# The MLP's down projection in 32 half slices, one token tile each, woven with attention

## The chip, the cores and the metric

The kernel runs on the 8 cores of one Trainium2 chip (two dies of four cores), each core on its own 2 of the 16 sequences, with no exchange between them. The metric is the time of the slowest core on the device, in microseconds (us).

## The reference, cut to what matters

One decoder layer over x (16 sequences of 2048 tokens, width 1024, float32): a mixing part, then an MLP.

```python
u = rms_norm(h, norm_pre_mix); proj = u @ w_in          # 1024 -> 2632
# attention: an indexer scores all keys of each query, the top 256 causal keys stay,
# softmax over these with a relative bias (8 heads of 64, 2 key/value heads)
attn = sparse_attention(q, k, v, qi, layer_norm(ki), wi, rel_bias)
ssd = ssd_mixer(z, xbc, dt, ...)                        # Mamba-2, chunks of 128 tokens
mix = concatenate([attn, ssd]) @ w_out
h = h + rms_norm(mix, norm_post_mix)
f = rms_norm(h, norm_pre_mlp) @ w_mlp_up                # 1024 -> 4096
f = square(relu(f)) @ w_mlp_down                        # 4096 -> 1024
h = h + rms_norm(f, norm_post_mlp)
```

## The kernel before, in words

A core works in 16 pairs of token tiles (pair p: 2 tiles of 128 tokens; pairs 0 to 7 are the first sequence, 8 to 15 the second). Each pair goes through stages, and each stage is cut into numbered steps (`cut`):

- A, AN: norm of x, input projection of the pair (L565, L628).
- I: scores of the indexer, 128 queries against all keys so far. TensorE makes them (L651), ScalarE takes the relu (L999), VectorE sums the four index heads (L1269).
- T: VectorE alone finds each query's threshold by 26 bisections (L1302 counts, L1305 to L1311 are the small steps between) and writes the mask `negm` (L1323). Pairs 0 and 8 have no bisection, since they have at most 256 keys.
- AT: attention. Step j makes the scores of one key tile in banks 0 and 1 of `al` (L673, then the mask by L676 and for the nearest two tiles the bias by L680); ScalarE takes the exponential of both banks (L1012); the values of step j-1 are added in banks 2 and 3 (L692). The scores of step j+1 wait until the exponential of step j has read the banks. A pair at place q in its sequence has 4q + 5 steps, from 5 to 33.
- S, X: the state-space mixer; X has 20 steps, 10 for each tile, on TensorE, ScalarE and GpSimd in turn.
- O, O2: output projection (L818), residual, norm and transposes.
- U: MLP up in 16 slices (L840); ScalarE relu (L1159), GpSimd square (L1479).
- D: MLP down (L853) in 16 slices. Slice k takes one weight block of 512 input rows (four chunks `f4`) and 512 output columns, and does both tiles a = 0, 1 of the pair, 4 matmuls of 128x512 each. The sums stay in bank 2a + nh of `be` over 8 slices.
- F: final norm and residual, output.

All engines walk one list, `order`, written before the run, and each takes its own part of every step; each engine keeps strictly to the list. Round p of the list mixes three pairs. For 1 <= p <= 15 it is: I of pair p woven with U of pair p-2 and the first half of X of pair p-1; T of pair p; AT of pair p-1 woven with D of pair p-2 (`both`), the first half of that woven with the second half of X, the second with AN and SN; F of pair p-2; then S, O and A. VectorE has only I and T. In round 16, AT of pair 15 is woven with all of U and D of pair 14 and X of pair 15; round 17 has U, D and F of pair 15 alone. So in round 8 the attention steps are those of pair 7 (33) and the slices those of pair 6; in round 9 they are 5 and 16. `weave(a, b)` spreads the shorter list evenly in the longer.

The weights of U, D, O and A come in blocks of 512 KB (`wblk`) into a ring of 5 buffers. SyncE issues the loads in the list's order (L1606), four blocks ahead of the one in use, each after the block five before it was used up (for D the semaphore `p_dn`, one count for each slice). SyncE also loads x for stage AN (L1582), and waits there until the norm of the tile before (ScalarE, L916) is done.

Of the kernel before, what the change touches and what calls it, by code (L numbers as in the profile page):

```python
# [27 lines left out]
BLK_IN, BLK_OUT, BLK_UP, BLK_DN, N_BLK = 0, 11, 15, 31, 47  # L28
# [113 lines left out]
def build(nseq=2, nt=16):  # L142
# [281 lines left out]
    def cut(stage, p, n):  # L424
        return [(stage, p, k) for k in range(n)] if 0 <= p < NP else []
# [42 lines left out]
    for p in range(NP + 2):  # L468
        at = len(order)
        pa = p + 1 if p + 1 < NP and not first(p + 1) else -1  # L470
        up, dn = cut("U", p - 2, 16), cut("D", p - 2, 16)
        if first(p) or p >= NP:
            order += weave(s_AT(p - 1), weave(up, s_X(p - 1, 0, 10)) + weave(dn[0:8], s_X(p - 1, 10, 19))
                           + cut("AN", p, 2) + dn[8:16])
            order += cut("F", p - 2, 1) + s_third(-1, p - 1, p if p < NP else -1)
            order += s_I(p) + cut("T", p, 1) + cut("AN", pa, 2) + cut("SN", p, 1) + s_third(p, -1, pa)
        else:
            order += weave(weave(s_I(p), up), s_X(p - 1, 0, 10)) + cut("T", p, 1)
            both = weave(s_AT(p - 1), dn)
            h = len(both) // 2  # L480
            order += weave(both[0:h], s_X(p - 1, 10, 19))
            order += weave(both[h:], cut("AN", pa, 2) + cut("SN", p, 1))
            order += cut("F", p - 2, 1) + s_third(p, p - 1, pa)

        if p == 0:
            order[at:] = start(order[at:])
        elif p == 1:
            n = order.index(("T", 1, 0))
            order[at:n] = weave(order[at:n], cut("W", 0, NW + 3)[14:])
            n = order.index(("T", 1, 0))  # L490
            m = order.index(("S", 1, 0))
            order[n + 1:m] = weave(order[n + 1:m], cut("C", 0, 18))
# [4 lines left out]
    for st, p, k in order:  # L497
        if st == "U":
            blocks.append((BLK_UP + k, p_up, 16 * p + k + 1))
        elif st == "D":  # L500
            blocks.append((BLK_DN + 2 * (k % 8) + k // 8, p_dn, 16 * p + k + 1))
        elif st == "O" and k < 4:
            blocks.append((BLK_OUT + k, p_mix, 4 * p + k + 1))
        elif st == "A" and k in (2, 3):
# [30 lines left out]
    def tensor(e):  # L535
# [17 lines left out]
        def setup():  # L553
            pe.wait_ge(d_const, 96)
            for h in range(8):
                pe.wait_ge(v_lhs, h + 1)
                e.matmul(out=(ab(h) if h < 4 else bb(h - 4))[:, 0:384], lhsT=lhs_h[h], rhs=csetup[0:32, CS_OH:CS_OH + 384],
                         start=True, stop=True).then_inc(p_R, 1)
            pe.wait_ge(v_setup, 1)

        def fm(bank, col, w, c0):

# [280 lines left out]
            b_free[k % 2] = (a_r32, 16 * p + k + 1)  # L843

        def stage_D(p, k):
            fg, nh = k % 8, k // 8
            w = weights().rearrange("p (a b) -> p a b", a=4)
            pe.wait_ge(o_aT, 16 * p + 2 * fg + 2)
            for a in range(2):
                if fg == 0:  # L850
                    pe.wait_ge(*b_free[2 * a + nh])
                for f4 in range(4):
                    mm = e.matmul(out=bb(2 * a + nh), lhsT=aT[:, 4 * fg + f4, a * 128:(a + 1) * 128],  # L853
                                  rhs=w[:, f4, :], start=(fg == 0 and f4 == 0), stop=(fg == 7 and f4 == 3))
                b_free[2 * a + nh] = (a_tmpf, 2 * p + a + 1)
            mm.then_inc(p_dn, 1)

        setup()
        meet(1)
# [655 lines left out]
    def sync(e):  # L1515
# [104 lines left out]

        fill()
        for st, p, k in order:
            if st in ("U", "D") or (st == "O" and k < 4) or (st == "A" and k >= 2):
                taken += 1
                fill()
            if st == "W":
# [73 lines left out]
```

## Time and profile before

| what | value |
|---|---|
| time, median of 3 runs | 2896.64 us (2891.55, 2896.64, 2935.21) |
| time of the profiled execution | 2886.81 us |
| its span on the slowest core (core 1) | 2885.3 us |
| spans of the eight cores | 2867.4 to 2885.3 us |
| mean granted TensorE clock | 0.902 to 0.908 |
| TensorE, VectorE, ScalarE, GpSimd busy | 77%, 66%, 54%, 40% |

The span runs from the first to the last instruction of a core; the time of the execution has 1.5 us more around it. Busy shares are means over the span, and the stages differ much. A granted clock of 1.00 is 2.4 GHz and 0.50 is 1.2 GHz; values between are mixes over time. L numbers are lines of the kernel. Matmul ends are modelled, so starts are the safer reading.

### The profile page before, as it was taken

The page shows a single profiled execution, that of the slowest core. Times are in us where ns is not written, and L with a number is a line of the kernel's source. Part 1 is how long each engine was busy: PE and PEld are TensorE (multiplying, and loading weights), DVE is VectorE, ACT ScalarE, POOL GpSimd, SP SyncE. Part 2 cuts the span into 40 slices and gives each one's busy share as a digit, 9 for nine tenths or more (in the row PEclk, how much of TensorE's full clock was granted, in tenths as well). Part 3 has the DMA queues.
Part 4 walks back from the last instruction along what each step waited for, and adds up shares of the span by engine and source line. Part 5 has one row for each costly group of instructions (what it writes and reads, how often), then busy time and mean ns, then how long its engine had stood idle before and what let it go on. Part 6 is the DMA issues. An engine that isn't in the chain of part 4 may idle for free.

```text
span 2885.3 us, 46660 instructions; the slowest of 8 cores (2867.4 to 2885.3 us)
## 1 busy us (share of the span) xinstructions
PE 2220.3 (77%) x14629; PEld 1362.1 (47%) x14629; DVE 1903.9 (66%) x3147; ACT 1546.7 (54%) x2771; POOL 1150.2 (40%) x916
## 2 busy tenths in 40 slices
PE   1553788978788887878878798989788787882967
PEld 0331546464554635436346465556463634531525
DVE  1128275878889999998005466687989999998000
ACT  3234456565665656555555555566566555543541
POOL 1015344445372513615236363636262433612533
PEclk9875899999898998989989899999999999996989
DMA  9889965555454535436346656565463534421446
GB/s 287 277 272 190 204 217 191 197 187 183 164 169 161 183 117 176 139 127 204 108 140 197 212 176 212 176 212 176 169 196 133 195 120 161 146 95 66 139 153 212
DMA packets 159634, 507.61 MB, mean 176 GB/s; under 512 B 15521, under 2 KB 45217, under 8 KB 156322
## 3 DMA queue, kind: packets, MB, share of 16 engines
q1 hardware_dynamic: 148354, 489.42, 51.9%
q0 software_dynamic: 11040, 15.21, 3.4%
q8 instruction: 124, 2.03, 0.3%
q14 instruction: 116, 0.95, 0.1%
HBM read 480.45 MB, written 42.99 MB: 181 GB/s over the span
## 4 chain that ended last, share of the span: by engine, by line
DVE 34%; PE 32%; ACT 11%; issue 9%; DMA 6%; POOL 4%; SPq 2%; DVEq 1%; ACTq 0%; POOLq 0%
DVE arena L1302 21%; PE be L853 8%; DVE arena L1269 6%; PE be L840 6%; PE be L565 5%; PE be L818 3%; PE al L676 2%; DVE arena L1309 2%; DMA arena<-wblk 2%; DMA arena<-x 2%; DVE arena L1305 2%; PE al L692 2%; DVE arena L1311 1%; PE al L673 1%; SPq L1606 1%
## 5 line engine op out<-in xcount | busy, mean ns | idle before, releaser
L1302 DVE TENSOR_SCALAR_CACHE_REDUCE arena<-arena 128x384 int8<-128x384 f32 (+6 forms) x728 | 1045.6, 1473 | 0.8 <-issue 0.8
L1269 DVE SCALAR_TENSOR_TENSOR arena<-arena 128x512 f32<-128x512 f32 (+3 forms) x320 | 363.6, 1145 | 361.5 <-ACT arena L999 338.2
L840 PE MATMUL be<-arena 128*128 128x256 bf16 x4096 | 497.7, 280 | 14.1 <-ACT arena L1159 6.6
L853 PE MATMUL be<-arena 128*128 128x512 bf16 x2048 | 489.7, 387 | 5.5 <-DMA arena<-wblk 5.0
L1012 ACT ACTIVATE arena<-al 128x1024 bf16<-128x1024 f32 x272 | 278.0, 1022 | 375.8 <-PE al L676 243.4
L1479 POOL TENSOR_TENSOR arena<-arena 128x512 bf16<-128x512 f32 x256 | 309.9, 1217 | 386.8 <-ACT arena L1159 386.2
L840 PEld LDWEIGHTS be<-arena 128*128 128x128 bf16 x4096 | 400.4, 100 | 94.6 <-issue 37.6
L565 PE MATMUL be<-arena 128*128 128x256 bf16 x2048 | 272.7, 300 | 108.7 <-ACT arena L1132 89.7
L853 PEld LDWEIGHTS be<-arena 128*128 128x128 bf16 x2048 | 204.2, 100 | 253.2 <-issue 28.5
L565 PEld LDWEIGHTS be<-arena 128*128 128x128 bf16 x2048 | 218.8, 108 | 164.1 <-issue 117.2
L1159 ACT ACTIVATE arena<-be 128x512 f32<-128x512 f32 x256 | 152.6, 597 | 179.2 <-PE be L840 164.1
L673 PE MATMUL al<-arena 64*128 64x512 bf16 x544 | 109.5, 396 | 149.4 <-ACT arena L1012 116.7
L1462 POOL TENSOR_TENSOR arena<-arena 128x512 bf16<-128x512 f32 x32 | 40.6, 1269 | 407.9 <-ACT arena L1021 407.9
L1309 DVE TENSOR_TENSOR arena<-arena 128x2 f32<-128x2 f32 x364 | 144.4, 397 | 65.1 <-DVE arena L1305 65.1
L999 ACT ACTIVATE arena<-al 128x1024 f32<-128x1024 f32 (+3 forms) x160 | 143.5, 898 | 80.4 <-DVE arena L1269 79.8
L692 PE MATMUL al<-arena 128*128 128x512 bf16 x544 | 169.3, 394 | 3.3 <-ACT arena L1012 3.3
L676 PE MATMUL al<-arena 128*128 128x512 bf16 x544 | 171.2, 397 | 0.0
L673 PEld LDWEIGHTS al<-arena 64*128 64x128 bf16 x544 | 28.8, 93 | 255.4 <-issue 254.5
L1305 DVE SCALAR_TENSOR_TENSOR arena<-arena 128x2 f32<-128x2 f32 x364 | 118.6, 326 | 39.6 <-DVE arena L1302 1.8
L818 PE MATMUL be<-arena 128*128 128x512 bf16 x512 | 128.8, 415 | 6.0 <-ACT arena L1107 5.9
L1311 DVE TENSOR_TENSOR arena<-arena 128x2 f32<-128x2 f32 x364 | 106.3, 292 | 39.8 <-DVE arena L1309 2.4
L1470 POOL TENSOR_TENSOR arena<-arena 128x1024 f32<-128x1024 f32 x32 | 75.1, 2346 | 143.0 <-ACT arena L1132 143.0
(183 smaller groups left out, 3190.1 us busy)
## 6 DMA issues: line engine op xcount, KB each, us to landing
arena<-wblk SPq DMA_DIRECT2D x752, 512.0 KB, 4.6
arena<-x SPq DMA_DIRECT2D x64, 512.0 KB, 4.8
arena<-w_up SPq DMA_DIRECT2D x16, 1024.0 KB, 12.1
out<-arena SPq DMA_DIRECT2D x32, 512.0 KB, 3.0
arena<-w_in SPq DMA_DIRECT2D x8, 1408.0 KB, 14.5
wblk<-arena SPq DMA_DIRECT2D x16, 512.0 KB, 12.3
wblk<-w_down POOLq DMA_DIRECT2D x16, 512.0 KB, 50.0
wblk<-arena POOLq DMA_DIRECT2D x8, 704.0 KB, 14.2
```

Of the source, the lines that this page charges most:

```text
L565: mm = e.matmul(out=bb(bank)[:, col:col + 256], lhsT=wv[:, kc, c0:c0 + 128], rhs=uT[:, kc, :], start=(kc == 0), stop=(kc == 7))
L676: mm = e.matmul(out=ab(g), lhsT=negm[:, a, j * 128:(j + 1) * 128], rhs=I4, start=False, stop=(i - j > 1))
L692: mm = e.matmul(out=ab(2 + g), lhsT=v1[:, tile_at(j - 1), 64 * g:64 * g + 128], rhs=E_sb[n % 2][:, g, :], start=(j == 1), stop=(j == i + 1))
L818: mm = e.matmul(out=bb(2 * a + nh), lhsT=mixT[:, 4 * cg + c4, a * 128:(a + 1) * 128], rhs=w[:, c4, :], start=(cg == 0 and c4 == 0), stop=( ...
L840: mm = e.matmul(out=bb(k % 2)[:, f * 256:(f + 1) * 256], lhsT=wv[:, kc, f * 128:(f + 1) * 128], rhs=hnT[:, kc, :], start=(kc == 0), stop=( ...
L853: mm = e.matmul(out=bb(2 * a + nh), lhsT=aT[:, 4 * fg + f4, a * 128:(a + 1) * 128], rhs=w[:, f4, :], start=(fg == 0 and f4 == 0), stop=(fg ...
L1012: e.activation(out=flat(E_sb[n % 2]), in_=ab(0, 2), func=AF.Exp, scale=0.125).then_inc(a_E, 1)
L1269: e.scalar_tensor_tensor(out=Sc, in0=rr[n % 2][:, half, 0:wd], scalar=wI[p % 2][:, a, h:h + 1], in1=pert[:, c:c + wd] if h == 0 else Sc, o ...
L1302: e.tensor_scalar(out=junk8[:, a, 0:n], in0=S2[:, a, 0:n], scalar1=thr[:, a:a + 1], scalar2=None, op0=ALU.is_ge, op1=ALU.add, accum_out=cn ...
L1305: e.scalar_tensor_tensor(out=uw, in0=cnt, scalar=float(topk) - 0.5, in1=wtab[:, :, k], op0=ALU.is_ge, op1=ALU.mult).then_inc(v_uw, 1)
L1309: e.tensor_tensor(out=thr, in0=uw, in1=thp, op=ALU.add).then_inc(v_th, 1)
L1479: e.tensor_tensor(out=aT[:, 2 * k:2 * k + 2, :].rearrange("p a b -> p (a b)"), in0=r32[k % 2], in1=r32[k % 2], op=ALU.mult).then_inc(o_aT, 1)
```

## The change

D is cut into 32 steps where it had 16. Step k now does one tile, a = k % 2, of slice k // 2: four matmuls where there were eight. The even step takes the next weight block, the odd one uses the same buffer again (`last_weights`), and `p_dn` is counted once for each block, after the odd step. SyncE's list and the waits for blocks are kept to one for each two steps. As `weave` spreads a list by its length, the 32 half slices fall in finer alternation with the steps of AT, X, AN and SN; in round 16 the balance of the weave shifts too, since D now has 32 of the entries: 13 steps of AT stand in the part with U and 20 in the part with D, before 17 and 16. The matmuls, their operands and the banks are as before.

```diff
-        up, dn = cut("U", p - 2, 16), cut("D", p - 2, 16)
+        up, dn = cut("U", p - 2, 16), cut("D", p - 2, 32)
         if first(p) or p >= NP:
-            order += weave(s_AT(p - 1), weave(up, s_X(p - 1, 0, 10)) + weave(dn[0:8], s_X(p - 1, 10, 19))
-                           + cut("AN", p, 2) + dn[8:16])
+            order += weave(s_AT(p - 1), weave(up, s_X(p - 1, 0, 10)) + weave(dn[0:16], s_X(p - 1, 10, 19))
+                           + cut("AN", p, 2) + dn[16:32])
...
-        elif st == "D":
-            blocks.append((BLK_DN + 2 * (k % 8) + k // 8, p_dn, 16 * p + k + 1))
+        elif st == "D" and k % 2 == 0:
+            blocks.append((BLK_DN + 2 * (k // 2 % 8) + k // 16, p_dn, 16 * p + k // 2 + 1))
...
+        def last_weights():
+            return ring[(taken[0] - 1) % N_RING]
...
         def stage_D(p, k):
-            fg, nh = k % 8, k // 8
-            w = weights().rearrange("p (a b) -> p a b", a=4)
+            fg, nh, a = k // 2 % 8, k // 16, k % 2
+            w = (weights() if a == 0 else last_weights()).rearrange("p (a b) -> p a b", a=4)
             pe.wait_ge(o_aT, 16 * p + 2 * fg + 2)
-            for a in range(2):
-                if fg == 0:
-                    pe.wait_ge(*b_free[2 * a + nh])
-                for f4 in range(4):
-                    mm = e.matmul(out=bb(2 * a + nh), lhsT=aT[:, 4 * fg + f4, a * 128:(a + 1) * 128],
-                                  rhs=w[:, f4, :], start=(fg == 0 and f4 == 0), stop=(fg == 7 and f4 == 3))
-                b_free[2 * a + nh] = (a_tmpf, 2 * p + a + 1)
-            mm.then_inc(p_dn, 1)
+            if fg == 0:
+                pe.wait_ge(*b_free[2 * a + nh])
+            for f4 in range(4):
+                mm = e.matmul(out=bb(2 * a + nh), lhsT=aT[:, 4 * fg + f4, a * 128:(a + 1) * 128],
+                              rhs=w[:, f4, :], start=(fg == 0 and f4 == 0), stop=(fg == 7 and f4 == 3))
+            b_free[2 * a + nh] = (a_tmpf, 2 * p + a + 1)
+            if a == 1:
+                mm.then_inc(p_dn, 1)
...
-            if st in ("U", "D") or (st == "O" and k < 4) or (st == "A" and k >= 2):
+            if st == "U" or (st == "D" and k % 2 == 0) or (st == "O" and k < 4) or (st == "A" and k >= 2):
```

## Rows read from the trace of the kernel before

**Rows 1.** Page, busy time and the span in 40 slices (tenths busy).

```profile
PE 2220.3 (77%) x14629; PEld 1362.1 (47%) x14629; DVE 1903.9 (66%) x3147; ACT 1546.7 (54%) x2771; POOL 1150.2 (40%) x916
...
PE   1553788978788887878878798989788787882967
...
DVE  1128275878889999998005466687989999998000
```

**Rows 2.** Page, shares of the chain that ended last, by engine and by line.

```profile
DVE 34%; PE 32%; ACT 11%; issue 9%; DMA 6%; POOL 4%; SPq 2%; DVEq 1%; ACTq 0%; POOLq 0%
DVE arena L1302 21%; PE be L853 8%; DVE arena L1269 6%; PE be L840 6%; PE be L565 5%; PE be L818 3%; PE al L676 2%; DVE arena L1309 2%; DMA arena<-wblk 2%; DMA arena<-x 2%; DVE arena L1305 2%; PE al L692 2%; DVE arena L1311 1%; PE al L673 1%; SPq L1606 1%
```

**Rows 3.** Waits of TensorE in rounds 2, 7, 8, 9, 16: total us, times, longest.

```profile
PE al L673 <- ACT arena L1012: 4.0, 2, 3.7
...
PE al L673 <- ACT arena L1012: 14.6, 13, 2.8
...
PE al L673 <- ACT arena L1012: 16.3, 16, 2.8
...
PE be L853 <- DMA arena<-wblk: 5.0, 1, 5.0
...
PE al L673 <- ACT arena L1012: 3.7, 5, 0.9
```

**Rows 4.** Timeline of TensorE, round 8: start, us, what, idle before and releaser.

```profile
1418.44 0.61 PE L673 MATMUL al<-arena 64*128 64x512 bf16 x2 [2.78 <-ACT arena L1012]
...
1443.31 0.39 PE L673 MATMUL al<-arena 64*128 64x512 bf16 x2
...
1444.07 0.59 PE L692 MATMUL al<-arena 128*128 128x512 bf16 x2
1445.56 0.39 PE L673 MATMUL al<-arena 64*128 64x512 bf16 x2 [0.89 <-ACT arena L1012]
...
1446.32 0.59 PE L692 MATMUL al<-arena 128*128 128x512 bf16 x2
1446.75 1.89 PE L853 MATMUL be<-arena 128*128 128x512 bf16 x8
1448.58 0.39 PE L673 MATMUL al<-arena 64*128 64x512 bf16 x2
```

**Rows 5.** Timeline of all engines, round 8: one score step and its exponential.

```profile
1387.17 0.39 PE L673 MATMUL al<-arena 64*128 64x512 bf16 x2 [0.89 <-ACT arena L1012]
...
1388.25 1.02 ACT L1012 ACTIVATE arena<-al 128x1024 bf16<-128x1024 f32 x1 [1.23 <-PE al L676]
```

**Rows 6.** Timeline of VectorE: first scoring work of rounds 7, 9 and 13.

```profile
1148.06 2.46 DVE L1269 SCALAR_TENSOR_TENSOR arena<-arena 128x512 f32<-128x512 f32 x3
...
1524.45 1.34 DVE L1269 SCALAR_TENSOR_TENSOR arena<-arena 128x384 f32<-128x384 f32 x2 [63.01 <-ACT arena L999]
...
2109.93 1.62 DVE L1269 SCALAR_TENSOR_TENSOR arena<-arena 128x512 f32<-128x512 f32 x2 [0.69 <-ACT arena L999]
```

**Rows 7.** Timeline of TensorE, start of round 16.

```profile
2665.65 0.61 PE L673 MATMUL al<-arena 64*128 64x512 bf16 x2 [32.66 <-DVE arena L1323]
```

**Rows 8.** Round 9: SyncE's queue, TensorE; round 8: SyncE's wait (total us, times, longest).

```profile
1571.15 3.77 SPq L1606 DMA_DIRECT2D arena<-wblk  x3
...
1586.32 0.85 SPq L1606 DMA_DIRECT2D arena<-wblk  x2
...
1593.21 3.57 PE L853 MATMUL be<-arena 128*128 128x512 bf16 x8 [4.96 <-DMA arena<-wblk]
...
SPq L125 <- ACT arena L916: 24.2, 2, 14.4
```

**Rows 9.** Page, costliest groups: the bisection's small step.

```profile
L1309 DVE TENSOR_TENSOR arena<-arena 128x2 f32<-128x2 f32 x364 | 144.4, 397 | 65.1 <-DVE arena L1305 65.1
```

**Rows 10.** Windows: us, then busy us of PE, PEld, DVE, ACT, POOL; PEclk; DMA.

```profile
790.00:826.00 36.00, 34.49 (x302) 27.02 (x302) 28.47 (x23) 24.43 (x46) 31.23 (x23) 1.00 0.72 228
1368.00:1464.00 96.00, 78.83 (x372) 31.16 (x370) 0.43 (x2) 47.86 (x70) 15.59 (x16) 0.95 0.29 99
```

## The prediction

> **What bounds the kernel now.** I read the page first. Over the span TensorE is busy 77% and VectorE 66%, so neither bounds everything; the slices say where each does [rows 1]. VectorE is full (8 or 9 tenths) in slices 10 to 19 and again in 29 to 37, and at 0 in slices 20, 21 and 38 to 40, where TensorE is at 6 to 9. The chain that ended last is shared in the same way, 34% VectorE, 32% TensorE, and its largest line is the bisection of stage T (L1302, 21%); the down projection (L853) has 8%, the score matmuls (L676, L673) 2% and 1% [rows 2]. So the kernel has two limits in turn, and what the change is worth depends on the round it works in.
>
> Which limit holds in a round is read where VectorE starts on the scoring of the next round. In round 9 it had been idle for 63.01 us: TensorE sets the pace there. In round 13 the idle time is 0.69 us, a tie. In round 7 there is none: VectorE went from the end of the bisection straight into the new scores, and whatever TensorE gained was spent waiting [rows 6]. The bisection grows with the position in the sequence, and so I count rounds 2 to 4 and 8 to 12 and the stretch after the last bisection (round 16, where TensorE waited 32.66 us for the last mask [rows 7]) as TensorE's, and rounds 5 to 7 and 13 to 15 as VectorE's.
>
> Then I ask what TensorE loses in the woven stretch. It waits at the first score matmul (L673) for the exponential of the step before (L1012), since both use banks 0 and 1 of `al`. These waits grow with the number of attention steps: 4.0 us in round 2 (9 steps), 14.6 us in round 7 (29), 16.3 us in round 8 (33), but only 3.7 us in round 16, where 16 slices of the up projection are woven in too [rows 3]. Where there are at most 16 steps each already has a slice beside it. Only from round 5 on are there steps with nothing beside them.
>
> **What one step costs.** A step without a slice, from one L673 to the next in round 8, takes 1445.56 - 1443.31 = 2.25 us, of which 0.89 us is idle. A step with a whole slice takes 1448.58 - 1445.56 = 3.02 us and has no idle time [rows 4]. The 2.25 us are a chain: the exponential starts 1.08 us after the step's L673 and runs 1.02 us, and the next L673 follows [rows 5]. So the work of a bare step is 2.25 - 0.89 = 1.36 us. A whole slice (8 matmuls) adds 3.02 - 1.36 = 1.66 us, or 1.83 us by the starts of L853 and the next L673 [rows 4]; a half slice adds 0.83 to 0.92 us. A step with a half slice then has 2.19 to 2.28 us of work against a chain of 2.25 us. It takes 2.25 to 2.28 us, and the wait is almost exactly filled.
>
> **The change part by part.**
> Removed and added instructions: none. The 128 matmuls of a pair's down projection, their weight loads, the waits and the one increment for each weight block stay; the second half slice takes the block that the first took. I cost the two calls for one at nothing.
>
> Round 8, before 33 steps and 16 slices: 16 steps of 3.02 us and 17 of 2.25 us. After, 32 halves stand beside 33 steps, which all go at 2.25 to 2.28 us. A pair of steps falls from 5.27 to 4.50 to 4.56 us, by 0.71 to 0.77 us. Three of the 16 slices I leave out: they stand where ScalarE is late for another reason (the change from one tile to the next, 2.78 us before the L673 at 1418.44 [rows 4], and the norms of stage AN). 13 x 0.71 to 0.77 = 9.2 to 10.0 us; I take **9.5 us**. The ends are 0 and the whole 16.3 us of waits [rows 3]. VectorE is idle then (63.01 us [rows 6]), so the gain is not given back in this round.
>
> Rounds 9 to 12 and 2 to 4: 5 to 17 steps for 32 halves. What is left of waits there (4.0 us in round 2 [rows 3]) is ScalarE being late in one or two places, and the amount of down projection ahead of them stays within a half slice of what it was. I take **0**, between -3 (half of the waits filled in some of them) and +3 (a slice less ahead of the late exponential, 0.83 us in each of four).
>
> Round 9 also has a wait for weights of 5.0 us [rows 3]. SyncE issued three blocks from 1571.15 us, then stood behind the load of the next x, which waits for the norm of the one before, until 1586.32 us; the block landed and TensorE went on at 1593.21 us, its next 8 matmuls taking 3.57 us instead of 1.89 us [rows 8, 4]. In the new order one exponential stands ahead of a late step of stage X on ScalarE (its L1012 takes 1.02 us [rows 5]), so that norm comes about 1 us earlier: **-1 us**, between -6 and +2.
>
> Rounds 5 to 7 and 13 to 15: the steps shrink as in round 8 (up to 14.6 us of waits in round 7 [rows 3]), but what is late next is VectorE's bisection, so **0** reaches the end. TensorE, ScalarE and GpSimd come to the next round's up projection some us earlier, and a few of GpSimd's products then run under the end of the bisection. Its small steps show 397 ns in the mean [rows 9] and are longer where GpSimd works; I allow **+1 us**, bounds -3 and +3.
>
> Round 16: the weave is over both up and down parts, so 13 steps now stand with the 16 up slices and 20 with the 32 halves; before it was 17 and 16. No step is left bare, and 3.7 us of waits [rows 3] should mostly go: **-3 us**, between -3.7 and +3, the latter if stage X, in a shorter up part, is late through GpSimd.
>
> Sum: -9.5 + 0 - 1 + 1 - 3 = **-12.5 us**, and the shift of round 8 passes through rounds 9 to 16, because VectorE's work there starts from TensorE's.
>
> The profiled execution took 2886.81 us, the three timed ones 2891.55, 2896.64 and 2935.21 us. I set the last aside and take 2892 us, the mean of the other two and the profiled one, as the level: 2892 - 12.5 = 2879 us (against the profiled execution alone, 2874 us; against the median, 2884 us).
>
> **The rivals.**
> *VectorE takes it back.* If round 8's gain met a VectorE already at its limit in round 9, or if the halves ran no denser (work of 2.28 us and stage X's matmuls beside them above the chain), -3 us would be left: 2889 us. For it: round 13 is a tie. Against it: 63.01 us of idle time in round 9 [rows 6]. Chance 0.18.
> *Weights late: slower.* SyncE stands behind stage AN for up to 14.4 us, in round 8 as well [rows 8], with four blocks ahead. If the finer weave lets TensorE reach the fifth block before SyncE gets past, the wait of round 9 appears in rounds 2, 3, 10 and 11 too: 4.96 us and 3.57 - 1.89 = 1.68 us of slow matmuls behind it, 4 x 6.6 = 27 us, less the 12.5: 2906 us. It decides once four blocks and the steps between are used up in less than SyncE's wait. In round 8 they last 4 x 4.5 = 18 us, over 14.4. Chance 0.08.
> *More comes free.* In round 8 the granted clock was 0.95, at 1.00 in the dense stretch 790 to 826 us [rows 10]; if the filled waits hold it up, in several rounds, and VectorE's rounds give a little, 12 us more: 2867 us. Against it: an L673 right after a wait of 0.89 us runs at 2.4 GHz (0.39 us), only the one after 2.78 us at 1.2 GHz (0.61 us) [rows 4]. Chance 0.12.
> *A denser TensorE is slowed.* If the granted clock fell with density, from the 0.95 of round 8's stretch to 0.90, its 78.83 busy us [rows 10] would grow by 78.83 x (0.95/0.90 - 1) = 4.4 us, and no woven stretch of the other eight TensorE rounds is longer, save the last: at most some 9 x 4.4 = 40 us, half of it 20 us: 2899 us. Against it, 34.49 busy us of 36 went at a granted 1.00, which is 2.4 GHz [rows 10], on all eight cores in the same program. Chance 0.03. (The Trainium skill, TensorE: Matmul & The Clock Gate, section Seeing it yourself, says that a peak-current limit takes a whole die to 13/16 of the clock once three of its cores run dense matmuls, and that rule speaks against this change. By it, as an estimate from the page's figure, round 8 alone would lose 13 us. The window at 1.00 speaks against it here.)
> *The change doesn't do what it says*, for instance if the half slices end up in the same places: excluded, the order is in the program.
>
> **How the numbers follow.** Chances: forecast 0.59, the others 0.18, 0.08, 0.12, 0.03. The likeliest, 2879 us, has +-6 of unknown costs and +-5 between executions. The range takes in 2867 and 2889 with that spread: 2864 to 2896 us. 2% (about what a measurement of this kernel can tell from no change) is 58 us, which no case reaches: faster 0.02, same 0.96, slower 0.02.
>
> **What would show it.** In round 8: intervals between L673 of 2.25 to 2.3 us throughout, waits on L1012 of some 4 us or less for 16.3, and the stretch from 1368 to 1464 us shorter by 9 to 10 us. Round 7: waits gone as well, and VectorE's scoring of the next round still without idle time ahead of it. Round 16: the 32.66 us wait as long as before or longer. The weights' wait of round 9 near 4 to 5 us. I am wrong if the intervals in round 8 stay above 2.5 us, if waits for wblk appear in other rounds, or if small steps of the bisection grow by more than a few us in sum.

## The result and the profile after

| | before | after |
|---|---|---|
| median of 20 timed runs each, same chip | 2898.03 us | 2879.61 us |
| ratio, with its 95% interval | | 0.9936 [0.9921, 0.9951] |
| profiled execution | 2886.81 us | 2877.31 us |
| spans of the eight cores | 2867.4 to 2885.3 us | 2847.7 to 2875.8 us |
| mean over the cores of the end of the last arithmetic, 3.0 us before the span ends | 2874.3 us | 2863.1 us |

The ratio is worth 18.5 us here. A later set of runs on another chip gave 0.9968 [0.9951, 0.9984], or 9.3 us, and the two profiles differ by 9.5 us on the slowest core and by 11.2 us in the mean of the eight. In some executions a pair of cores or a whole die ends later at a lower mean granted TensorE clock than the others, so medians here are over all executions, ratios leave out those in which it slows the whole by more than 1%, and "level runs" are those in which the mean clocks of the four pairs of cores also lie within 0.012 of each other. The medians of the level runs in the second set are 2891.05 us before and 2878.2 us after, 12.9 us apart. So the change brings some 9 to 18 us, and 11 to 13 us is where the closest comparisons lie; 2879 us and -12.5 us had been forecast. The two intervals, 14 to 23 us and 5 to 14 us, only touch, and the forecast lies in the second alone.

All lines below L558 have moved: L673 is now L676, L676 is L679, L692 is L695, L853 is L855, L1012 is L1015, L818 is L821, L1269 is L1272, L1302 is L1305, and L1305 to L1311 are L1308 to L1314. The kernel after, page: the span in slices and the chain's shares, for [rows 1, 2].

```profile
PE 2234.0 (78%) x14629; PEld 1365.0 (47%) x14629; DVE 1906.7 (66%) x3147; ACT 1547.9 (54%) x2771; POOL 1144.4 (40%) x916
...
PE   1552788989798896887979797979898787782967
...
DVE  1128276878989999998005466787989999998000
...
DVE 34%; PE 34%; ACT 11%; issue 9%; DMA 7%; POOL 3%; SPq 1%; DVEq 1%; ACTq 0%; POOLq 0%
```

The instruction counts are equal, and the chain's shares nearly so, with 2% more of TensorE. On the page the change can hardly be seen; it shows in the stretches. TensorE's waits for the exponential in the attention stretches of rounds 2, 7, 8 and 16 and for weights in round 9 (us in total, times, longest), for [rows 3]:

```profile
PE al L676 <- ACT arena L1015: 4.3, 2, 2.9
...
PE al L676 <- ACT arena L1015: 5.0, 3, 3.5
...
PE al L676 <- ACT arena L1015: 5.4, 3, 3.5
...
PE be L855 <- DMA arena<-wblk: 5.0, 1, 5.0
...
PE al L676 <- ACT arena L1015: 1.7, 2, 1.4
```

The rows are those of rounds 2, 7, 8, 9 and 16, in this order. In round 8, 16 waits have become 3, and 16.3 us have become 5.4; in round 7, 14.6 have become 5.0. The three that are left are the longer ones, at the change of tile and the norms. The timeline of TensorE in round 8 (start, us, idle time before), for [rows 4]:

```profile
1430.78 0.39 PE L676 MATMUL al<-arena 64*128 64x512 bf16 x2 [1.64 <-ACT arena L1015]
...
1433.03 0.39 PE L676 MATMUL al<-arena 64*128 64x512 bf16 x2
1433.35 0.60 PE L679 MATMUL al<-arena 128*128 128x512 bf16 x2
1433.80 0.59 PE L695 MATMUL al<-arena 128*128 128x512 bf16 x2
1434.23 1.03 PE L855 MATMUL be<-arena 128*128 128x512 bf16 x4
1435.28 0.39 PE L676 MATMUL al<-arena 64*128 64x512 bf16 x2
```

Every step has its four matmuls of the down projection, no idle time, and an interval of 1435.28 - 1433.03 = 2.25 us, where 3.02 and 2.25 us had taken turns. TensorE's work and the chain over the exponential are now equally long. The windows, with columns as in [rows 10], the stretch being 84 us long:

```profile
1370.00:1454.00 84.00, 78.00 (x377) 30.89 (x374) 0.43 (x2) 48.16 (x71) 16.10 (x16) 0.98 0.34 116
```

TensorE is busy for 93% of it, where it was 82% of the 96 us of [rows 10], with the same busy time (78.00 us for 78.83): what left the stretch is idle time.

The other stretches, for [rows 6, 7, 8]: VectorE's first scoring work of rounds 7, 9 and 13; then TensorE at the start of round 16 and in round 9.

```profile
1153.15 3.33 DVE L1272 SCALAR_TENSOR_TENSOR arena<-arena 128x512 f32<-128x512 f32 x4
...
1515.24 1.34 DVE L1272 SCALAR_TENSOR_TENSOR arena<-arena 128x384 f32<-128x384 f32 x2 [64.13 <-ACT arena L1002]
...
2103.05 1.62 DVE L1272 SCALAR_TENSOR_TENSOR arena<-arena 128x512 f32<-128x512 f32 x2 [0.70 <-ACT arena L1002]
...
2656.08 0.61 PE L676 MATMUL al<-arena 64*128 64x512 bf16 x2 [40.83 <-DVE arena L1326]
...
1585.01 3.31 PE L855 MATMUL be<-arena 128*128 128x512 bf16 x8 [4.99 <-DMA arena<-wblk]
```

VectorE still goes into round 7's scores without idle time, and TensorE stands 40.83 us before the last mask where it stood 32.66: what rounds 13 to 15 save on TensorE ends as that wait. The wait for weights in round 9 is as it was.

**Where the time went.** In both traces I took the time from VectorE's first scoring instruction of one pair to that of the next, on each core, and the mean over the eight cores. The last column has the same difference between the second traces of the two kernels, before_again and after_again, without cores 4 and 5 of the latter, which ran at 0.81 for some 200 us (experiments 4 and 5):

| stretch | before, us | after, us | difference | second traces |
|---|---|---|---|---|
| start, rounds 0 and 1 | 339.9 | 340.2 | +0.3 | +1.2 |
| rounds 2 to 4 | 449.9 | 451.9 | +2.0 | 0.0 |
| rounds 5 to 7 | 558.2 | 557.7 | -0.5 | +0.7 |
| round 8 | 173.9 | 161.5 | -12.4 | -12.7 |
| round 9 | 138.5 | 136.1 | -2.4 | -0.2 |
| rounds 10 to 12 | 444.6 | 446.9 | +2.3 | +0.3 |
| rounds 13 to 15 | 552.0 | 552.5 | +0.5 | -0.3 |
| round 16, attention | 108.6 | 105.8 | -2.8 | -2.8 |
| from there to the end | 108.6 | 110.5 | +1.9 | +1.4 |
| whole | 2874.3 | 2863.1 | -11.2 | -12.3 |

Rounds 8 and 16 repeat. The differences of some 2 us in the rows between them don't; two traces of one kernel differ by up to 1.7 us in such a row.

The attention stretch itself, woven with the half slices, is shorter in nearly every round: by 8.1 us in round 6's and 9.6 us in round 7's (76.3 to 68.2, 85.5 to 75.9), 12.3 us in round 8's (94.1 to 81.8), 7.9 and 8.1 us in rounds 14 and 15. Of these 46 us only about round 8's 12.3 reach the end. The 1.9 us behind the last attention stretch are TensorE's clock, in part; its mean over these matmuls of the output projection was 0.81 before and 0.72 after, and they took longer by as much:

```profile
2771.25 9.67 PE L821 MATMUL be<-arena 128*128 128x512 bf16 x32 [5.91 <-ACT arena L1110]
```

The same 32 matmuls took 8.73 us before, 0.94 us less. Why the clock came up later is not shown.

### The profile page after: what moved, and what is told of

The parts are those of the page before. It is cut to its first block, busy times and chain, and to the rows that moved or that the text cites. A ratio compares the mean times of both kernels' runs of the same rounds, so it can differ in the third digit from the quotient of the medians.

```text
span 2875.8 us, 46660 instructions; the slowest of 8 cores (2847.7 to 2875.8 us)
## 1 busy us (share of the span) xinstructions
PE 2234.0 (78%) x14629; PEld 1365.0 (47%) x14629; DVE 1906.7 (66%) x3147; ACT 1547.9 (54%) x2771; POOL 1144.4 (40%) x916
## 4 chain that ended last, share of the span: by engine, by line
DVE 34%; PE 34%; ACT 11%; issue 9%; DMA 7%; POOL 3%; SPq 1%; DVEq 1%; ACTq 0%; POOLq 0%
DVE arena L1305 21%; PE be L855 7%; PE be L843 7%; DVE arena L1272 6%; PE be L568 5%; DMA arena<-wblk 3%; PE be L821 3%; DMA arena<-x 3%; PE al L679 2%; DVE arena L1314 2%; DVE arena L1312 2%; PE al L695 2%; DVE arena L1308 2%; PE al L676 1%; PE be L631 1%
## 5 line engine op out<-in xcount | busy, mean ns | idle before, releaser
L1305 DVE TENSOR_SCALAR_CACHE_REDUCE arena<-arena 128x384 int8<-128x384 f32 (+6 forms) x728 | 1045.4, 1473 | 0.8 <-issue 0.8
L1272 DVE SCALAR_TENSOR_TENSOR arena<-arena 128x512 f32<-128x512 f32 (+3 forms) x320 | 360.8, 1136 | 364.8 <-ACT arena L1002 341.5
L843 PE MATMUL be<-arena 128*128 128x256 bf16 x4096 | 509.4, 284 | 15.9 <-ACT arena L1162 9.8
L855 PE MATMUL be<-arena 128*128 128x512 bf16 x2048 | 500.4, 384 | 6.2 <-DMA arena<-wblk 6.2
L1015 ACT ACTIVATE arena<-al 128x1024 bf16<-128x1024 f32 x272 | 278.1, 1022 | 346.1 <-PE al L679 217.6
L568 PE MATMUL be<-arena 128*128 128x256 bf16 x2048 | 278.7, 305 | 106.6 <-ACT arena L1135 89.4
L855 PEld LDWEIGHTS be<-arena 128*128 128x128 bf16 x2048 | 201.4, 99 | 246.3 <-issue 21.2
L676 PE MATMUL al<-arena 64*128 64x512 bf16 x544 | 107.8, 388 | 111.8 <-ACT arena L1015 68.8
L1312 DVE TENSOR_TENSOR arena<-arena 128x2 f32<-128x2 f32 x364 | 127.9, 351 | 65.0 <-DVE arena L1308 65.0
L679 PE MATMUL al<-arena 128*128 128x512 bf16 x544 | 168.7, 393 | 0.0
L695 PE MATMUL al<-arena 128*128 128x512 bf16 x544 | 166.4, 388 | 0.9 <-ACT arena L1015 0.6
L1314 DVE TENSOR_TENSOR arena<-arena 128x2 f32<-128x2 f32 x364 | 130.1, 357 | 39.9 <-DVE arena L1312 2.4
L1308 DVE SCALAR_TENSOR_TENSOR arena<-arena 128x2 f32<-128x2 f32 x364 | 122.5, 337 | 39.6 <-DVE arena L1305 1.8
L821 PE MATMUL be<-arena 128*128 128x512 bf16 x512 | 131.6, 422 | 6.1 <-ACT arena L1110 5.9
L676 PEld LDWEIGHTS al<-arena 64*128 64x128 bf16 x544 | 29.8, 93 | 223.5 <-issue 223.4
## 6 DMA issues: line engine op xcount, KB each, us to landing
wblk<-arena POOLq DMA_DIRECT2D x8, 704.0 KB, 13.6
```

Of the source, the lines that this page charges most:

```text
L568: mm = e.matmul(out=bb(bank)[:, col:col + 256], lhsT=wv[:, kc, c0:c0 + 128], rhs=uT[:, kc, :], start=(kc == 0), stop=(kc == 7))
L679: mm = e.matmul(out=ab(g), lhsT=negm[:, a, j * 128:(j + 1) * 128], rhs=I4, start=False, stop=(i - j > 1))
L695: mm = e.matmul(out=ab(2 + g), lhsT=v1[:, tile_at(j - 1), 64 * g:64 * g + 128], rhs=E_sb[n % 2][:, g, :], start=(j == 1), stop=(j == i + 1))
L821: mm = e.matmul(out=bb(2 * a + nh), lhsT=mixT[:, 4 * cg + c4, a * 128:(a + 1) * 128], rhs=w[:, c4, :], start=(cg == 0 and c4 == 0), stop=( ...
L843: mm = e.matmul(out=bb(k % 2)[:, f * 256:(f + 1) * 256], lhsT=wv[:, kc, f * 128:(f + 1) * 128], rhs=hnT[:, kc, :], start=(kc == 0), stop=( ...
L1015: e.activation(out=flat(E_sb[n % 2]), in_=ab(0, 2), func=AF.Exp, scale=0.125).then_inc(a_E, 1)
```

## The experiments

Times are medians; the ratio is that to the kernel before on the same chip. "By the marks" means as in the table above; in the profiles of listonly, vec, quarters and xr8 the pairs of cores that ran at 0.81 for tens of us on end are left out of the means. Runs that shared a chip: r8only, not8, listonly and after_again (before 2892.01 us; level runs 2891.05); before_again, vec, quarters and xr8 (2891.52; 2889.05); bis_before, bis_after, quarters_again and best (2890.04; 2889.65).

### 1. Half slices in round 8 alone (r8only)

```diff
+    HALF = (8,)
...
+        nd = 32 if p in HALF else 16
-        up, dn = cut("U", p - 2, 16), cut("D", p - 2, 32)
+        up, dn = cut("U", p - 2, 16), cut("D", p - 2, nd)
```

In the other rounds a slice is whole, as before.

> The down projection is in 32 half slices in round 8 alone, in 16 whole slices in all other rounds. The theory of the prediction: round 8 carries most of the gain, so 9 to 12 us less than the kernel before (ratio 0.996 to 0.997), its score steps at 2.25 us, and the stretch of its attention steps 10 to 12 us shorter. Rival, that the gain is spread over all rounds (weights, clock, stage order): at most 4 us less, ratio 0.9985 or above.

Measured: 2883.89 us, ratio 0.9957 [0.9934, 0.9981], 12.4 us; level runs 2880.6, 10.5 us. Its round 8, by the same marks, is 164.3 us, 9.6 less than before. Round 8 alone gives most of the gain, 10.5 of 12.9 us by the level runs. TensorE's timeline in its round 8:

```profile
1440.80 0.39 PE L683 MATMUL al<-arena 64*128 64x512 bf16 x2
...
1442.00 1.03 PE L864 MATMUL be<-arena 128*128 128x512 bf16 x4
1443.05 0.39 PE L683 MATMUL al<-arena 64*128 64x512 bf16 x2
```

### 2. Half slices everywhere but in round 8 (not8)

```diff
+    HALF = tuple(r for r in range(18) if r != 8)
```

> Half slices in every round but round 8. The theory of the prediction: VectorE hides what rounds 5 to 7 and 13 to 15 save, the rounds with at most 17 steps save nothing, round 16 about 3 us that the last stretch may take back: 0 to 5 us less than before (ratio 0.998 to 1.000). Rival, that the measured 18 us come from all rounds: 8 us or more less, ratio 0.997 or below.

Measured: 2891.67 us, ratio 1.0003 [0.9987, 1.002]; level runs 2888.5, 2.5 us less than before. Its round 8 is 171.0 us, 2.9 less than before, though its steps there are the old ones, as TensorE's timeline shows:

```profile
1436.47 0.39 PE L683 MATMUL al<-arena 64*128 64x512 bf16 x2
...
1438.71 0.39 PE L683 MATMUL al<-arena 64*128 64x512 bf16 x2 [0.89 <-ACT arena L1024]
```

So 2.9 us of round 8's gain come from round 7: TensorE ends that round's attention earlier and hands the lead on. The traces bear this out. In the mean over the cores TensorE begins round 8's up projection 23.9 us ahead of VectorE's first scoring there, for 16.7 us before, and the attention starts 16.3 us behind that mark, for 18.3; the attention stretch itself is as long as it was (93.9 and 94.2 us). The two parts, 9.6 and 2.9 us, add up to the 12.4 us of the whole change.

### 3. The list of 32 entries, but the matmuls in whole slices (listonly)

The even entry does all eight matmuls, the odd one nothing. The weave, the places of X and the shift in round 16 are those of the change.

```diff
         def stage_D(p, k):
+            if k % 2 == 1:
+                return
...
+            for a in range(2):
```

> The list has the 32 entries of the changed kernel, in the same places, but the even entry does all eight matmuls of its block and the odd one nothing: the placement of attention, X, AN and SN steps is that of the change, the filler is not split. The theory: filling each step's wait needs the split, since whole slices beside every other step leave the other one bare; round 8 stays at 5.27 us for two steps and only round 16's balance and the order in round 9 are left: 0 to 4 us less than before. Rival, that the gain comes from the new places of the other stages in the list: 12 to 18 us less, as the change itself.

Measured: 2903.86 us, ratio 1.0035 [1.002, 1.005], 10 us slower (level runs 2898.8, 7.7 us), which none of the expectations had. Round 8 is then as before, with the wait at every second step:

```profile
1435.92 0.39 PE L676 MATMUL al<-arena 64*128 64x512 bf16 x2 [0.89 <-ACT arena L1017]
...
1437.12 1.89 PE L858 MATMUL be<-arena 128*128 128x512 bf16 x8
1439.79 0.39 PE L676 MATMUL al<-arena 64*128 64x512 bf16 x2 [0.78 <-ACT arena L1017]
```

That the gain needs the cut of the matmuls and not only the new order is shown. The loss is in VectorE's rounds: by the marks, round 13 took 174.1 us for 169.1 and round 15 took 201.2 for 196.8. Pair 15's stage T shows what it is made of. VectorE's groups there (count, then busy us and mean ns), the kernel before:

```profile
L1302 DVE TENSOR_SCALAR_CACHE_REDUCE arena<-arena 128x1920 int8<-128x1920 f32 (+1 forms) x52 | 116.3, 2273 | 0.0
L1309 DVE TENSOR_TENSOR arena<-arena 128x2 f32<-128x2 f32 x26 | 8.1, 312 | 4.8 <-DVE arena L1305 4.8
L1305 DVE SCALAR_TENSOR_TENSOR arena<-arena 128x2 f32<-128x2 f32 x26 | 7.8, 300 | 2.7
...
L1311 DVE TENSOR_TENSOR arena<-arena 128x2 f32<-128x2 f32 x26 | 4.2, 162 | 2.7
```

And the same groups of listonly:

```profile
L1307 DVE TENSOR_SCALAR_CACHE_REDUCE arena<-arena 128x1920 int8<-128x1920 f32 (+1 forms) x52 | 116.3, 2273 | 0.0
L1314 DVE TENSOR_TENSOR arena<-arena 128x2 f32<-128x2 f32 x26 | 9.5, 364 | 4.9 <-DVE arena L1310 4.9
L1316 DVE TENSOR_TENSOR arena<-arena 128x2 f32<-128x2 f32 x26 | 8.3, 319 | 2.7
L1310 DVE SCALAR_TENSOR_TENSOR arena<-arena 128x2 f32<-128x2 f32 x26 | 7.3, 280 | 2.7
```

The large counts take 116.3 us in both. The three small steps, which work on two numbers for each partition, take 8.1 + 7.8 + 4.2 = 20.1 us and 9.5 + 8.3 + 7.3 = 25.1 us, and that is the whole lengthening (from the first count of T(15) to its last small step, 145.0 and 149.8 us in the mean over the cores). In the kernel after they take 20.9 us. Over all six of VectorE's rounds the small steps of listonly take 12.7 us more than before, and these rounds are 13 us longer.

An instruction of 0.16 us at its shortest thus costs more than twice that in the mean, and the partner is GpSimd. In listonly's pair 15, VectorE's small steps with GpSimd idle (first) and at work:

```profile
2602.04 0.16 DVE L1310 SCALAR_TENSOR_TENSOR arena<-arena 128x2 f32<-128x2 f32 x1
...
2612.56 1.81 DVE L1310 SCALAR_TENSOR_TENSOR arena<-arena 128x2 f32<-128x2 f32 x1
2614.54 2.32 DVE L1314 TENSOR_TENSOR arena<-arena 128x2 f32<-128x2 f32 x1 [0.17 <-DVE arena L1310]
```

and GpSimd's products at the same time:

```profile
2612.00 2.35 POOL L1490 TENSOR_TENSOR arena<-arena 128x1024 f32<-128x1024 f32 x1 [2.76 <-ACT arena L1178]
2614.49 2.35 POOL L1492 TENSOR_TENSOR arena<-arena 128x1024 f32<-128x1024 f32 x1
```

Each slow step begins inside a product and ends with it, at 2614.37 and 2614.35 us, then at 2616.86 and 2616.84. In the trace of the kernel before, all eight cores have 8736 small steps. GpSimd was idle beside 6703 of them, and none of these took over 0.17 us, although ScalarE was at work beside 3962; all 1388 that took over 0.2 us ran beside GpSimd. In the two groups above, nine of the 78 steps lie beside GpSimd and take 9.0 and 13.9 us; the other 69 take 11.1 us in both. The Trainium skill, GPSIMD Engine Reference, section 1. Specifications, says that GpSimd shares its SBUF interfaces with VectorE, and that instructions with two SBUF inputs contend for them; these three have such inputs, and the trace agrees. No run here stopped GpSimd. Cores 2 and 3 of this profile also ran at 0.81 from 1641 to 1803 us, the end of round 9 and round 10.

### 4 and 5. Both kernels again (after_again, before_again)

> The changed kernel once more, beside the three above on one chip, for a second profile of it. By the sum of the prediction 12.5 us less than before (ratio 0.9957), by the 20 runs of the result 18 us less (0.9936). If the stretch of round 8 is again about 12 us shorter and rounds 5 to 7 and 13 to 15 end by VectorE, the theory holds and the rest is spread between executions.

Measured: 2878.56 us, ratio 0.9968 [0.9951, 0.9984].

> The kernel before, once more, for a second profile and as the noise of this comparison: ratio 1.000 within 0.002. If its steps in round 8 are again 2.25 and 3.02 us, the change of round 8 is no accident of one profile.

Measured: 2893.5 us, ratio 1.0004 [0.9984, 1.0024], its steps in round 8 are again 2.25 and 3.02 us, and its stages, by the marks, are within 1.4 us of those of the first profile. The kernel before repeats. The profile of after_again shows what can disturb either of them. Windows of 1380 to 1400 us, inside round 8, on cores 3, 4, 5 and 6 in that order, one row each (columns as in [rows 10]):

```profile
1380.00:1400.00 20.00, 19.85 (x98) 7.55 (x95) 0.00 (x0) 11.10 (x18) 4.79 (x4) 1.00 0.35 106
1380.00:1400.00 20.00, 19.82 (x86) 7.06 (x87) 0.00 (x0) 9.15 (x11) 7.11 (x6) 0.81 0.33 106
1380.00:1400.00 20.00, 20.00 (x87) 6.94 (x86) 0.00 (x0) 8.37 (x10) 6.02 (x5) 0.81 0.28 90
1380.00:1400.00 20.00, 19.82 (x99) 7.70 (x99) 0.00 (x0) 9.34 (x11) 4.80 (x4) 1.00 0.32 108
```

Cores 4 and 5 are at 0.81, and the timeline of TensorE on core 5 shows what it does to a step whose idle time has been filled:

```profile
1383.03 0.43 PE L676 MATMUL al<-arena 64*128 64x512 bf16 x2
...
1384.44 1.22 PE L855 MATMUL be<-arena 128*128 128x512 bf16 x4
1385.60 0.44 PE L676 MATMUL al<-arena 64*128 64x512 bf16 x2
```

The interval is 1385.60 - 1383.03 = 2.57 us for 2.25. These two cores ended at 2885.8 and 2890.0 us, the other six 12.5 us in the mean ahead of the kernel before. A step without slack takes over the slowing of the clock; the old bare step had 0.89 us of idle time to absorb it.

### 6. Half slices in rounds 5 to 7 and 13 to 15 alone (vec)

```diff
+    HALF = (5, 6, 7, 13, 14, 15)
```

> Half slices in the rounds that VectorE sets (5 to 7 and 13 to 15) alone. The theory: attention steps shrink by 2 to 10 us a round and TensorE waits instead; VectorE's bisections get 2 to 4 us longer in rounds 6, 7 and 15, as GpSimd's products come under them: 0 to 8 us more than before (ratio 1.000 to 1.003). Rival, that TensorE's lead is worth something in rounds near a tie: 3 us or more less (ratio 0.999 or below).

Measured: 2889.58 us, ratio 1.0 [0.9977, 1.0023]; level runs 2885.7, 3.4 us less than before. The attention stretch of round 7 fell from 85.5 to 76.3 us, and TensorE's wait at the start of round 16, here on core 2, grew to this:

```profile
2669.52 0.61 PE L683 MATMUL al<-arena 64*128 64x512 bf16 x2 [42.94 <-DVE arena L1335]
```

Nearly 10 us for 32.66, and the work behind it starts no earlier (2665.65 us before). Round 8 is 171.2 us, 2.7 less than before: the lead from round 7 again. By the level runs the rival of a lead that is worth 3 us or more came true; the interval of the ratio, 7 us to either side, can't tell the two apart.

### 7 and 11. Quarter slices (quarters, quarters_again)

```diff
-        up, dn = cut("U", p - 2, 16), cut("D", p - 2, 32)
+        up, dn = cut("U", p - 2, 16), cut("D", p - 2, 64)
...
-            for f4 in range(4):
+            for f4 in (2 * h, 2 * h + 1):
```

> 64 quarter slices of two matmuls each, in all rounds. The theory: a step's chain of 2.25 us is already filled by a half slice, two quarters fill it as well, so the time of the changed kernel within 4 us (ratio 0.993 to 0.999). Rival, that finer filler goes on paying: 8 us or more below the changed kernel. Rival, that the finer order costs something of its own (GpSimd against VectorE, late steps): 5 us or more above it.

> The 64 quarter slices once more, beside the next kernel on one chip. In runs whose four pairs of cores show the same clock it took 2872.5 us in the median, 16.5 us less than before; the same again (13 to 20 us less) if that was no accident.

Measured: 2888.96 us, 0.996 [0.9924, 0.9995], and 2883.71 us, 0.9964 [0.9945, 0.9983]. The level runs are at 2872.5 us (before 2889.05) and 2876.0 us (2889.65), 16.5 and 13.6 us less, for the halves' 12.9. Finer than half is worth at most a few us more, which fits a step that already stands at the chain's 2.25 us.

### 8. Half slices in round 8, and x loaded from ScalarE's queue (xr8)

The load of the next x no longer stands in SyncE's queue ahead of the weight blocks.

```diff
+                act.wait_ge(a_xb, u + 1)
+                e.dma_start(out=xt, in_=x_d[(u + 1) * 128:(u + 2) * 128, :]).then_inc(d_x, 16)
...
-            if st == "AN" and 2 * p + k + 1 < 2 * NP:
-                load_x(2 * p + k + 1)
```

> Half slices in round 8 alone, and the loads of x for stage AN are issued by ScalarE behind its norm, so that SyncE no longer stands in front of the weight loads. The theory: the wait for weights in round 9 (4.7 us, and 1.7 us of slow matmuls) goes, and some us before round 2, where SyncE and x are in the chain: 5 to 12 us less than with half slices in round 8 alone, so 17 to 25 us less than before (ratio 0.991 to 0.994). Rival, that the block is late for another reason (the transfers share the DMA engines): no more than 13 us less (0.9955).

Measured: 2882.53 us, ratio 0.997 [0.9952, 0.9989], about 9 us, and level runs at 2878.8, 10.3 us: no more than round 8 alone (r8only), so the expected 17 to 25 us were wrong. The edit does what it was meant to. SyncE's queue in round 9, r8only:

```profile
1587.21 0.33 SPq L1594 DMA_DIRECT2D arena<-x  x1
1587.63 0.86 SPq L1618 DMA_DIRECT2D arena<-wblk  x2
```

and xr8, where nothing stands between the blocks:

```profile
1561.44 31.12 SPq L1621 DMA_DIRECT2D arena<-wblk  x15
```

The attention stretch of round 9 falls from 37.8 to 32.6 us, and the wait for `wblk` is gone. The start up to round 2 is also shorter, 331.1 us for r8only's 340.8. But rounds 2 to 4 take 457.1 us for 451.3 (round 2 152.8 for 150.0), and round 8 takes 167.6 us for 164.3. The load now stands in ScalarE's own order. Why it costs there was not separated.

### 9 and 10. 13 bisections in place of 26, with whole and with half slices (bis_before, bis_after)

Half of stage T is left out, so that the thresholds are coarse. VectorE then is never the limit.

```diff
-N_BIS = 26
+N_BIS = 13
```

> The kernel before with 13 bisections where there were 26: it leaves out half of the search for the threshold, so that VectorE has half of stage T's work and sets no round. This is the reference for the next kernel, with the change on top of the same cut. The round with the longest bisection (146 us) loses some 73 us of it, and TensorE sets the time there: 2650 to 2780 us.

> The changed kernel with 13 bisections where there were 26, the same cut. The theory: what rounds 5 to 7 and 13 to 15 save on TensorE is hidden by VectorE only. With VectorE out of the way the shorter attention stretches, by the mean over cores 2.1, 8.1, 9.6 in rounds 5 to 7, 12.3 in round 8 and 2.5, 7.9, 8.1 in rounds 13 to 15, 50 us in sum, reach the end: 40 to 55 us less than the kernel before with the same cut. Rival, that these rounds save nothing because the waits come back elsewhere on TensorE (ScalarE, weights): 12 to 20 us less, as with all bisections.

Measured: 2850.13 us, ratio 0.986 [0.9838, 0.9882], and 2845.92 us, the middle of six executions from 2793.9 to 2948.86 us, ratio 0.9687 [0.9657, 0.9716]. The two ratios, each to the kernel before, are 0.0173 apart, 50 us; in the profiles the mean core ends at 2828.7 and 2781.7 us, 47 us apart. That is rather too little, as cores 0 to 3 of bis_after ran at 0.81 for some 190 to 230 us; cores 4 to 7 alone are 59 us apart. The same change that is worth 11 us in the full kernel is worth four times that or more where TensorE sets every round's pace. By the marks 19.7 us of it lie in rounds 5 to 7, 24.9 in 13 to 15 and 10.7 in round 8: what rounds 5 to 7 and 13 to 15 save is real, and the bisection holds it back in the full kernel. VectorE's first scoring work of round 6, whole slices:

```profile
962.44 1.62 DVE L1269 SCALAR_TENSOR_TENSOR arena<-arena 128x512 f32<-128x512 f32 x2 [58.77 <-ACT arena L999]
```

The same with half slices:

```profile
951.94 1.62 DVE L1272 SCALAR_TENSOR_TENSOR arena<-arena 128x512 f32<-128x512 f32 x2 [55.99 <-ACT arena L1002]
```

The expectation for the time of bis_before was far off (2650 to 2780 us). Halving T freed only 2874.3 - 2828.7 = 45.6 us, some 8 us for each of the six rounds: TensorE follows close behind VectorE there. By the marks rounds 5 to 7 became 21.7 us shorter and rounds 13 to 15 33.5 us, but round 8 14.2 us longer (188.1 us for 173.9), because TensorE comes to it behind VectorE: the attention starts 33.0 us after VectorE's first scoring there, for 18.3.

### 12. Quarters in all rounds but 4 and 12 (best)

By the marks, rounds 4 and 12 had become longer by 3.1 and 3.6 us with quarter slices.

```diff
+    def parts(p):
+        return 1 if p + 2 in (4, 12) else 4
...
+        nd = 16 * parts(p - 2)
```

> Quarter slices in all rounds but 4 and 12, where whole slices stay. In the traces rounds 4 and 12 got 3.1 and 3.6 us longer with quarters (VectorE's bisection there 3.5 us longer), the others shorter or the same. The theory: these 6 us come back, 19 to 26 us less than the kernel before, 3 to 8 us less than with quarters everywhere. Rival, that rounds 4 and 12 hand their loss on and the next round's start levels it out: within 2 us of the quarters.

Measured: 2870.91 us, ratio 0.993 [0.9909, 0.9951], about 20 us; level runs 2867.9, 21.8 us less than before and 8 us less than quarters_again on the same chip. Round 4 went back to 156.8 us (158.4 with quarters, 155.3 before) and round 12 to 155.3 (159.4 and 155.8). This is faster than the kernel before, and by the level runs faster than the kernel after as well (21.8 us for 12.9 us, on different chips). Beside quarters on one chip the 8 us are more than those two rounds add up to, and the rest isn't explained. Only six executions stand behind this median.

## Why the prediction was right, and where it wasn't

**What bounds the kernel.** Held, and it is the step on which all rests. That rounds 5 to 7 and 13 to 15 are VectorE's was read from idle time before the first scoring [rows 6]; vec moved the end by 3.4 us at most, and with half the bisections the same halves are worth 47 us.

**The interval.** 2.25 to 2.28 us forecast, 2.25 us seen. The sum of the work of a bare step and a half slice against the chain over the exponential was right.

**Round 8: -9.5 us.** Measured -12.4 us. Two steps failed here. The first is the three slices left out: the attention stretch itself became 12.3 us shorter (11.8 in r8only), where 9 to 10 us had been forecast, so all 16 pairs of steps paid (16 x 0.77 = 12.3), and the granted clock, which rose from 0.95 to 0.98, may have had a part. In r8only 2.2 us of the 11.8 were lost outside the stretch, 1.7 of them between its end and the next scoring (63.2 us for 61.5), and why isn't known; that the rest, 9.6 us, meets the 9.5 forecast is luck in part. The second is "what is late next is VectorE's bisection, so 0 reaches the end" for rounds 5 to 7. vec and not8, in which round 8's own steps are whole slices, show 2.7 and 2.9 us less in round 8. TensorE left round 7 earlier and began round 8's up projection earlier (16.7 us ahead of the mark, 23.9 in not8); in round 8 VectorE has hardly anything to do, as pair 8 has few keys and no bisection, so the attention follows on that projection and takes over some 2 us of the lead. In the other VectorE rounds a long bisection swallows it.

**Rounds 2 to 4 and 10 to 12: 0, at most +3 us.** Measured +2.0 and +2.3, in sum +4.3 us, beyond the bound, but 0.0 and +0.3 us between the second traces. What both pairs of traces show is a longer bisection in rounds 4 and 12, from the first count to the last small step by 2.9 and 1.2 us in the first and by 2.1 and 3.0 us in the second. In round 4 the small steps take 28.7 us for 25.8, which is the whole of the 2.9. The cost of small steps beside GpSimd was put in VectorE's own rounds alone, and at nothing here; that term was mis-sized. best gives back most of what quarters cost in rounds 4 and 12. That more small steps fall under GpSimd's products is seen in the trace; which of the moved steps brings them there stays open.

**Round 9's weights: -1 us.** Measured -2.4 us for the round, and -0.2 between the second traces. The block's own wait is as before (4.96 and 4.99 us), so it was not the norm coming earlier; a late step's wait of 2.0 us for the exponential in the same stretch is gone.

**VectorE's rounds: 0 and +1 us.** Measured -0.5 and +0.5 us. The bisection did get longer, by 7.0 us in sum over its rounds 5 to 7 and 13 to 15 (6.8 in the second traces), more than the +1 us allowed for it and more than the "few us in sum" that the prediction named as a sign of being wrong. The rest of these rounds became shorter by as much, which was not forecast; so the 0 came out by an offset.

**Round 16: -3 us.** Measured -2.8 us, then +1.9 us up to the end. The waits fell from 3.7 to 1.7 us. That what follows may run at a lower clock was in no term.

**The sum.** -12.5 us forecast, -11.2 us by the traces: -12.4 - 2.4 - 2.8 from rounds 8, 9 and 16, and +4.3, +1.9 and +0.3 against them; -12.3 us by the second traces. Misses of about 3 us, with opposite signs, met, and the total was better than its parts. The time was met, 2879.61 us for 2879, partly by luck too: the level of 2892 us was taken 6 us under the median of 20 runs before, and the difference of the medians, 18.5 us, is 6 us more than forecast.

**The rivals.** *VectorE takes it back* fell: round 9 kept its 64.13 us of idle time. *Weights late* fell: the only new wait for `wblk` in rounds 2, 3, 10 and 11 is one of 1.2 us in round 10. *More comes free* came in part: the clock in the round 8 stretch rose from 0.95 to 0.98 (0.93 to 0.96 before and 0.95 to 1.00 after on the eight cores), and round 16's attention gave its 2.8 us. *A denser TensorE is slowed* isn't settled. Every core of the kernel after spent 35 to 125 us at 0.81 in the first trace, in pieces of up to 16 us that lie outside the attention stretch of round 8, and in after_again two pairs did for longer; neither trace of the kernel before has any. What it cost can't be separated: core 6, with 125 us of it, ended first, at 2847.7 us.

## What to carry to other kernels

Cut a filler so that its pieces are as many as the waits, and as long as one wait: here 0.89 us of idle time in every second step, and pieces that bring each step to just the length of its chain. Count the gain only in the rounds whose pace that engine sets, and ask of the last round before each of them whether its lead is handed on; of 46 us saved in attention stretches 12 reached the end. After that, filling in the other rounds isn't free where it moves GpSimd's products under VectorE's small steps: take the cut round by round.

## What the runs showed of the hardware

The granted clock of TensorE has, beside 1.00 and 0.50, a level of 0.81 that came to pairs of cores: 4 and 5 and for shorter pieces 6 and 7 in after_again, 2 and 3 in listonly, 6 and 7 in vec and quarters_again, 0 and 1 together with 6 and 7 in quarters and xr8, 0 and 1 and later 2 and 3 in bis_after, mostly for tens of us up to some 100 us, while the other pair of the same die was at 1.00 (the windows above). In the trace of the kernel after, all four pairs had it in short pieces; one on core 6 (columns as in [rows 10]):

```profile
1783.00:1792.00 9.00, 9.00 (x74) 6.81 (x73) 5.54 (x6) 4.28 (x7) 8.63 (x8) 0.81 0.80 254
```

The Trainium skill, TensorE: Matmul & The Clock Gate, section Seeing it yourself, says that a peak-current limit takes the whole die to 13/16 of the clock once three of its cores run dense matmuls. The level agrees (13/16 is 0.81). The reach doesn't agree in these traces, since cores 6 and 7 stood at 1.00 beside 4 and 5, and the other cores stood at 1.00 with TensorE busy for 19.8 of the 20 us. A whole die does stand lower in other executions, of which there is no trace: in one of the kernel before, of 3067.17 us, the mean clocks were 0.777 to 0.779 on cores 4 to 7 and 0.905 to 0.907 on cores 0 to 3. Whether the denser kernel comes to 0.81 more often is open. Both traces of the kernel before are without it and both of the kernel after have it, but r8only, not8 and best are without it too, and listonly, which isn't denser, has it.

The other is the price of VectorE's smallest instructions beside GpSimd. The same 78 of them took 20.1, 20.9 or 25.1 us in one stage T, while the long counts in the same stage did not change by 0.1 us. With GpSimd idle each takes 0.16 us; one that starts under a product of GpSimd can last to the product's end, up to 2.3 us (the rows of listonly).
